# A decode-and-prefill layer with expert lookup: second tile finished during the last V pages, first choice ahead of the sample, last query weights in a home of their own

### What is the reference?

```python
def layer(l, x, c, mixer):
    sh1, sc1, g1, sh2, sc2, g2 = jnp.split((jax.nn.silu(c) @ w_ada[l] + b_ada[l])[:, None, :], 6, axis=-1)
    ...
    attn, mem, new_state = mixer(*parts)
    mixed = jnp.concatenate([attn * beta_attn[l], mem * beta_mlstm[l]], axis=-1).astype(x.dtype)
    x = layer_norm(ALPHA * x + g1 * (mixed @ w_out[l]), ln1_g[l], ln1_b[l])
    h2 = (standardize(x) * (1.0 + sc2) + sh2).astype(x.dtype)
    f = peer(h2.reshape(-1, D_MODEL), w_query[l], sub_keys[l], expert_u[l], expert_v[l]).reshape(x.shape)
    x = layer_norm(ALPHA * x + g2 * f, ln2_g[l], ln2_b[l])
    return x, new_state

def peer_rows(h, w_query, sub_keys, expert_u, expert_v):
    R = h.shape[0]
    qry = (h @ w_query).astype(jnp.float32).reshape(R, PEER_HEADS, 2, PEER_KEY_DIM // 2)
    half = jnp.einsum('rpsd,snd->rpsn', qry, sub_keys.astype(jnp.float32))
    half_s, half_i = lax.top_k(half, PEER_TOPK)
    ...
    best_s, best_j = lax.top_k(cand_s, PEER_TOPK)
    idx = jnp.take_along_axis(cand_i, best_j, axis=-1)
    g = jax.nn.softmax(best_s, axis=-1)
    act = jax.nn.gelu(jnp.einsum('rd,rpkd->rpk', h, expert_u[idx]).astype(jnp.float32))
    return jnp.einsum('rpk,rpkd->rd', (g * act).astype(h.dtype), expert_v[idx])
```

### What was edited?

- TensorE makes the whole output product of tile 1 (`y_rows(1, ...)`) before the last four V page groups, with one page group inside each half. `norm2(1)` on VectorE starts then, and the last values and the sample's rows are worked in between its two norms.
- The first two query products of tile 0 use a first 1 MB piece of the query weights, which is loaded when the ring's third quarter is free. They and the first scores come before the sample's output product. The first choice (`topk(0, ...)`) stands ahead of `norm2(2)`; `rows_picked(0)` moves into the first dots. The sub-keys are loaded and transposed earlier.
- All eight query products that come from the ring are made for tile 0 first, and then for tile 1 and the sample in a second pass.
- GpSimd makes the sample's two reciprocal roots between the first gathers. The first V gathers are written later: four at the end of unit 0, four more during unit 1.
- The last 2 MB of query weights go to `WQ_LAST`, free columns of `mod` and `ra`, and no longer wait for the third block's use. The sample's partial products `YP` move from `lt` and `w` to `r1`.

```diff
 def v_col(s):
 
-    return (UR + (s + UR // 2) % UR) * DM
+    return (UR + s) * DM
...
+        FIRST_BANK = [0, 2] + [4 + c % 2 for c in range(6)]
...
-        YP = LT[:, 512:1024], W2[:, 0:N]
+        YP = [R1[:, 4096 + N * e:4096 + N * (e + 1)] for e in range(2)]
...
-        SLOT = [0, 1, 2, 3] + [n % 2 for n in range(4, BQ)] + [3, 2]
+        SLOT = [0, 1, 2, 3] + [n % 2 for n in range(4, BQ)] + [2, 3]
         WQ_LATE = MOD[:, 0:4 * DM]
+        WQ_LAST = [MOD[:, 4 * DM:6 * DM], RA[:, 3 * DM:5 * DM]]
...
+                if c == 10:
+                    q.wait_ge(sems("kv_used"), KQ + 16)
+                    load(SKN.rearrange("p (s d) -> p s d", s=2), A["sub_keys"].rearrange("o s n d -> (o n) s d"), "sk_in")
...
+            first = ring[:, SLOT[BQ], :].rearrange("p (k n) -> p k n", k=KT)
+            q.wait_ge(sems("kv_used"), 2 * KQ - 2)
+            load(first[:, :, 0:2 * P], w_q[:, :, 0:2 * P], "wq_first")
+            load(first[:, :, 2 * P:N], w_q[:, :, 2 * P:N], block_sem(BQ)[0])
             q.wait_ge(sems("kv_used"), 2 * KQ)
-            load(SKN.rearrange("p (s d) -> p s d", s=2), A["sub_keys"].rearrange("o s n d -> (o n) s d"), "sk_in")
-            for j in range(2):
-                weights(BQ + j, w_q, j)
+            weights(BQ + 1, w_q, 1)
             q.wait_ge(sems("h2_ready"), 2)
             load(SSHIFT, mods[0:NB, 3 * DM:4 * DM], "ln1_in")
...
-            q.wait_ge(sems("wq_used"), 1)
-            load(WQ_LATE.rearrange("p (k n) -> p k n", k=KT), w_q[:, :, 3 * N:4 * N], "wq_in")
+            q.wait_ge(sems("stored"), 16 * 12)
+            for e in range(2):
+                load(WQ_LAST[e].rearrange("p (k n) -> p k n", k=4), w_q[:, 4 * e:4 * e + 4, 3 * N:4 * N], "wq_last")
...
             q.wait_ge(sems("idx_ready"), 1)
             for k in range(UR):
                 gather_u(0, k)
+                if k in (2, 5):
+                    rsqrt(2)
             for k in range(UR, PK):
                 gather_u(0, k)
-                if k > UR:
-                    gather_v(0, k - UR - 1)
-            gather_v(0, UR - 1)
+                if k >= PK - 3:
+                    gather_v(0, k - PK + 3)
+            gather_v(0, 3)
             for n in range(LAST - 1):
                 q.wait_ge(sems("idx_ready"), n + 2)
                 for k in range(PK):
                     gather_u(n + 1, k)
-                    if n or k >= UR:
+                    if n == 0 and k < UR // 2:
+                        gather_v(0, UR // 2 + k)
+                    elif n or k >= UR:
                         gather_v(n, k)
...
-            def values_between(k):
-
-                if k == 5:
-                    values()
-
-            values()
+            def page_at(at):
+
+                def between(k):
+                    if k == at:
+                        values(1)
+                return between
+
             E.wait("kq_used", 2)
-            y_rows(1, 0, values_between)
-            y_rows(1, 1, None, range(0, 4))
-            values()
+            y_rows(1, 0, page_at(5))
+            E.op(y_rows(1, 1, page_at(0)), "y_mm")
+            values(4)
             h2_T(0)
             E.wait("smem_ready")
             for h in range(MH):
                 m = tr(bank[5][0:NB, h * P:(h + 1) * P], numS[:, h * 8:(h + 1) * 8])
             E.op(m, "smem_mm")
+            q.wait_ge(sems("sk_in"), 16)
+            for e in range(2):
+                m = tr(bank[7][:, e * P:(e + 1) * P], SKN[:, e * P:(e + 1) * P])
+            E.op(m, "tail_mm")
 
             E.wait("vo_ready")
             for e in range(2):
                 m = mm(bank[6][0:NB, :], cst[:, C_SUM + 8 * e:C_SUM + 8 * e + 8], VO[:, e, :],
                        start=(e == 0), stop=(e == 1))
             E.op(m, "gate_mm")
-            E.op(y_rows(1, 1, None, range(4, KT)), "y_mm")
-            q.wait_ge(sems("sk_in"), 16)
-            for e in range(2):
-                m = tr(bank[4][:, e * P:(e + 1) * P], SKN[:, e * P:(e + 1) * P])
-            E.op(m, "tail_mm")
-
...
+            def queries(c, to, cols):
+
+                for k in range(KT):
+                    if c < 12:
+                        w, at = (ring[:, SLOT[BQ + c // 4], :] if c < 8 else WQ_LATE), k * N + c % 4 * P
+                    else:
+                        w, at = WQ_LAST[k // 4], k % 4 * N + c % 4 * P
+                    m = mm(to[:, cols], w[:, at:at + P], HTv[:, k, cols],
+                           start=(k == 0), stop=(k == KT - 1))
+                E.op(m, "tail_mm")
+
+            E.wait("h2T_out")
+            q.wait_ge(sems("wq_first"), 16)
+            for c in range(2):
+                queries(c, bank[FIRST_BANK[c]], slice(0, P))
+            E.wait("h2T_out")
             E.wait("smem_ready")
-            E.wait("h2T_out", 2)
             mix_T(2, 4)
+            q.wait_ge(sems("q_out"), 2)
+            scores(0)
             E.wait("mixT_out")
             for j in range(2):
                 E.op(sample_parts(bank[6 + j], ring[:, SLOT[BO + j], :]), "tail_mm")
...
+            h2_T(1)
             block_in(BQ)
-            for c in range(4):
-                if c >= 2:
+            E.wait("h2T_out")
+            for c in range(2, 8):
+                if c == 4:
+                    pick_rows(0)
+                    block_in(BQ + 1)
+                if c >= 4:
                     q.wait_ge(sems("q_out"), c - 1)
-                queries(c, bank[4 + c % 2], slice(0, P))
-                if c == 1:
-                    q.wait_ge(sems("q_out"), 2)
-                    scores(0)
-            q.wait_ge(sems("q_out"), 4)
-            h2_T(1)
-            scores(1)
-            E.wait("h2T_out")
+                queries(c, bank[FIRST_BANK[c]], slice(0, P))
+                if c == 4:
+                    q.wait_ge(sems("q_out"), 4)
+                    scores(1)
+            q.wait_ge(sems("q_out"), 8)
             h2_T(2)
             E.wait("h2T_out")
             for c in range(8):
-                if c == 4:
-                    block_in(BQ + 1)
                 if c >= 4:
-                    q.wait_ge(sems("q_out"), c + 1)
-                queries(c, bank[Q_BANK[c]], slice(P if c < 4 else 0, R))
+                    q.wait_ge(sems("q_out"), c + 5)
+                queries(c, bank[Q_BANK[c]], slice(P, R))
                 if c % 4 == 3:
                     used()
                     q.sem_inc(sems("v_slot_free"), UR // 2)
-                if c == 3:
-                    pick_rows(0)
 
             def late_queries(c):
 
-                if c % 4 == 0:
-                    q.wait_ge(sems("wq_in"), 16 * (c // 4 - 1))
-                q.wait_ge(sems("q_out"), c + 3)
+                if c == 8:
+                    q.wait_ge(sems("wq_in"), 16)
+                if c == 12:
+                    q.wait_ge(sems("wq_last"), 32)
+                q.wait_ge(sems("q_out"), c + 7)
                 queries(c, bank[Q_BANK[c]], slice(0, R))
-                if c == 11:
-                    E.sync()
-                    q.sem_inc(sems("wq_used"), 1)
...
                 weights_T(n)
+                if n == 0:
+                    q.wait_ge(sems("q_out"), 14)
...
 
+            def first_query_out(c):
+
+                E.wait("tail_mm")
+                E.op(a.activation(QT[:, c // 2, c % 2, :], bank[FIRST_BANK[c]][:, 0:P], ACT.Copy), "q_out")
+
...
                     E.wait("tail_mm")
-                    E.op(a.activation(SKT, bank[4][:, 0:256], ACT.Copy), "h2T_out")
+                    E.op(a.activation(SKT, bank[7][:, 0:256], ACT.Copy), "h2T_out")
+                    for c in range(2):
+                        first_query_out(c)
                 E.wait("tail_mm")
                 for k in range(KT):
                     m = a.activation(HTv[:, k, r0:r0 + rows], bank[b0 + k // 4][:, (k % 4) * rows:(k % 4 + 1) * rows],
...
                     E.op(a.activation(QT[:, h:h + PH + 2:PH + 1, e, :], new[:, 0:SEQ].rearrange("p (t r) -> p t r", t=2), ACT.Copy))
                 for j in range(2):
                     E.op(a.activation(QT[:, PH, e, 64 * j + h * NB:64 * j + (h + 1) * NB], new[:, SEQ:R], ACT.Copy), "q_out" if j else None)
 
-            for c in range(4):
-                E.wait("tail_mm")
-                E.op(a.activation(QT[:, c // 2, c % 2, :], bank[4 + c % 2][:, 0:P], ACT.Copy), "q_out")
             h2T_out(1)
+            for c in range(2, 6):
+                first_query_out(c)
             h2_to_bank(0)
+            for c in range(6, 8):
+                first_query_out(c)
+            h2T_out(2)
             best(0)
-            h2T_out(2)
             for c in range(8):
                 query_out(c)
 
...
-            def norm2(t):
+            def norm2(t, between=()):
 
                 E.wait("y_mm")
...
                     step(v.tensor_scalar(var, var, EPS, None, ALU.add), "var_ready")
+                    if between and turn == 0:
+                        between[0]()
```

(119 more changed lines are left out.)

### What does the profiler show before the change?

One profiled execution on the slowest core, in us unless ns is written; L12 is line 12 of the kernel. 1 busy time (PEld: TensorE's weight loads), 2 busy tenths in 40 slices (PEclk: granted clock), 3 DMA queues, 4 the chain that ended last, 5 costly groups with the idle time before them and its releaser, 6 DMA issues.

```text
span 1113.8 us, 10117 instructions
## 1 busy us (share of the span) xinstructions
PE 857.8 (77%) x3007; PEld 312.1 (28%) x3007; DVE 750.7 (67%) x1708; ACT 101.3 (9%) x320; POOL 629.0 (56%) x608
## 2 busy tenths in 40 slices
PE   2799994687797964987888777777777777777776
PEld 0565633243422463322232111111111111111111
DVE  2367888444575679876675867776877766776754
ACT  0111112371100110000000000000000000000000
POOL 0045556940000037677677677777677777777772
PEclk9899996698899987899999899999999999999998
DMA  9979999689999559999999999999999999999995
GB/s 323 389 266 373 387 393 374 234 320 354 336 348 378 203 193 410 360 410 406 408 409 410 409 409 409 410 410 409 410 410 410 410 409 410 409 409 409 406 408 203
DMA packets 141629, 413.21 MB, mean 371 GB/s; under 512 B 14900, under 2 KB 21977, under 8 KB 138477
## 3 DMA queue, kind: packets, MB, share of 16 engines
q0 software_dynamic: 76608, 278.97, 63.2%
q1 hardware_dynamic: 49844, 110.13, 27.3%
q10 hardware_dynamic: 15122, 23.47, 6.0%
HBM read 406.18 MB, written 6.37 MB: 370 GB/s over the span
## 4 chain that ended last, share of the span: by engine, by line
DMA 39%; POOL 21%; DVE 12%; PE 11%; issue 9%; SPq 6%; ACT 2%; ACTq 0%; POOLq 0%; DVEq 0%; PEldq 0%
POOL ring L585 17%; DMA ring<-in_expert_v,vidx 15%; DMA ring<-in_expert_u,idx 12%; DMA ring<-in_cache_k 6%; PE bank L649 5%; PE bank L652 5%; SPq L462 4%; DVE ring L1913 4%; DMA ring<-in_cache_v 3%; DMA ring<-in_w_ada 3%; SPq L457 2%; DVE ra L1572 1%; POOL ht L551 1%; POOL mod L549 1%; PE bank L660 1%
## 5 line engine op out<-in xcount | busy, mean ns | idle before, releaser
L652 PE MATMUL bank<-ring,mix 128*32 128x512 f32 (+1 forms) x1088 | 460.7, 605 | 129.3 <-DMA ring<-in_expert_v,vidx 121.6
L1913 DVE CUSTOM_DVE_ANT_0 ring<-ring,bank 128x1024 f32<-128x1024 f32 x256 | 311.5, 1218 | 165.3 <-DMA ring<-in_expert_u,idx 163.9
L585 POOL DMA_INDIRECT ring<-in_expert_u,idx x264 | 251.2, 951 | 107.6 <-issue 63.8
L585 POOL DMA_INDIRECT ring<-in_expert_v,vidx x256 | 243.1, 950 | 85.0 <-issue 59.6
L652 PEld LDWEIGHTS bank<-ring,mix 128*32 128x32 f32 (+1 forms) x1088 | 88.7, 109 | 465.1 <-DMA ring<-in_expert_v,vidx 288.4
L541 POOL TENSOR_TENSOR ra<-ra 128x1024 f32<-128x1024 f32 x32 | 75.1, 2347 | 87.7 <-DVE ra L1572 87.7
L529 POOL TENSOR_TENSOR small<-small 128x1 f32<-128x1 f32 (+1 forms) x9 | 6.0, 670 | 167.8 <-DVE small L1823 141.1
L649 PE MATMUL bank<-ht,ring 128*128 128x264 f32 (+2 forms) x448 | 93.3, 371 | 8.0 <-ACT ht L1380 4.7
L1572 DVE TENSOR_TENSOR ra<-ring,bank 128x2048 f32<-128x2048 f32 x32 | 73.1, 2287 | 36.5 <-PE bank L649 19.5
L649 PE MATMUL bank<-ring,ht 128*128 128x512 f32 (+1 forms) x240 | 84.2, 630 | 2.5 <-ACT ht L1402 1.5
L649 PEld LDWEIGHTS bank<-ht,ring 128*128 128x128 f32 x448 | 79.3, 201 | 22.3 <-issue 5.7
(11 more groups left out here) (335 smaller groups left out, 730.5 us busy)
## 6 DMA issues: line engine op xcount, KB each, us to landing
ring<-in_cache_k SPq DMA_DIRECT2D x128, 256.0 KB, 8.6
ring<-in_cache_v SPq DMA_DIRECT2D x128, 256.0 KB, 6.1
ring<-in_w_ada SPq DMA_DIRECT2D x10, 2048.0 KB, 11.2
ring<-in_w_in ACTq DMA_DIRECT2D x5, 2048.0 KB, 14.8
ring<-in_expert_u,idx POOLq DMA_INDIRECT x264, 13.2
ring<-in_w_in SPq DMA_DIRECT2D x2, 2048.0 KB, 20.4
ring<-in_w_ada ACTq DMA_DIRECT2D x2, 2048.0 KB, 10.7
ring<-in_w_out SPq DMA_DIRECT2D x2, 2048.0 KB, 12.3
```

The lines of the kernel that those rows point to most:

```text
L585: nc.gpsimd.indirect_dma_start(ring_t[:, to:to + DM], None, table, bass.IndirectOffsetOnAxis(index[:, at:at + 1], 0)).then_inc(sems(f"{rin ...
L652: return nc.tensor.matmul(out, lhsT, rhs, start=False, stop=False, skip_group_check=True)
L1913: E.op(v.tensor_tensor_reduce(out=u, in0=u, in1=h2, scale=1.0, scalar=0.0, op0=ALU.mult, op1=ALU.add, accum_out=w[:, k:k + 1]), "u_slot_free")
```

### How fast was the old version?

| | before |
|---|---|
| median of 3 runs | 1117.0 us (1115.68 to 1117.97) |
| profiled execution | 1115.76 us |
| its span | 1113.8 us |
| PE busy | 857.8 us (77%) |
| DVE busy | 750.7 us (67%) |
| POOL busy | 629.0 us (56%) |
| ACT busy | 101.3 us (9%) |
| DMA moved | 413.21 MB, mean 371 GB/s |

### What did the forecast say?

The prediction took DMA, at 409 GB/s from the first gather on, as the bound. A 12 us lead by the second choice plus 3 us for the last query weights gave 15 us, so 1102 us, range 1096 to 1110.

### Did it help?

Run time went down by 1.7%.

| | before | after |
|---|---|---|
| median of 4 runs | 1116.4 us (1115.7 to 1118.0) | 1097.3 us (1095.9 to 1098.6) |
| ratio, 95% interval | | 0.9827 (0.9809 to 0.9844) |
| span of the profiled execution | 1113.8 us | 1096.7 us |
| PE / DVE / POOL busy | 857.8 / 750.7 / 629.0 us | 859.5 / 750.3 / 634.4 us |
| DMA moved | 413.21 MB, mean 371 GB/s | 413.21 MB, mean 377 GB/s |

The account below looks back on a forecast made before the run.

Parts of the forecast that it names:

- DMA as the bound: From the first gather on, DMA bounds at 409 GB/s (500 to 800 us); the gather stream's start and kept lead count.
- Start of the choice and of the stream: On VectorE and GpSimd: first choice at 379 us, first gather at 388.5, about 18.5 us earlier; first dot about 399.5.
- Not all of the lead stays: Between first and second choice: sample's norm delays dots, only eight gathers fit ahead, next eight at 1.8 us; lead 12 us.
- The last weights: Last 2 MB of query weights, some 5 us of DMA, move from the saturated stretch into earlier slack; 3 us counted.
- The sum of 12 and 3 us: Lead of 12 us by the second choice plus 3 us for the last query weights: 15 us, so 1102 us.
- The strongest way to be slower: GpSimd's in-order queue holds gathers behind the sample's reciprocal roots, V slots free later, steady stream starts later: about 1120 us.

### Why was the prediction right?

The forecast was 1102 us (1096 to 1110) and faster with a chance of 0.93; the kernel took 1097.3 us, against 1116.4 before.

**The main cause.** The second half of this kernel is a stream of gathers at 409 GB/s, with which DMA is full. The end lies a fixed number of bytes behind the point where DMA fills up. Before, DMA moved only 209 GB/s between 360 and 420 us, as VectorE had to finish tile 1 and the sample before it could choose the first experts. The change fills this hole to 327 GB/s. That is 7.1 MB more, or 17.3 us at 409 GB/s; a fuller DMA from 420 to 470 us adds 3.2 us, and the stage before 360 us, which varies from profile to profile, takes back 2.6. Together they are 17.8 us, against 17.1 us between the two profiled spans. Over eight kernels, the bytes moved by 470 us gave the span within 0.9 us. The largest single part is the order on VectorE: with tile 1's norm put back behind the last pages and the sample's norm put back ahead of the first choice, and all else as changed, the kernel took 1106.7 us, 9.4 us of the 19.1 us lost. Counted in the profiles to the end from VectorE's last values (its first step behind the last V pages), which leaves out what the stage before varies by, it is 11.1 of 18.4 us. So this order carries half to three fifths of the gain, and not more. In the kernel with both put back the rest came in two places: a lead over the kernel before, gather by gather, that rose by 3.0 us at the first reuse of V slots, and by 5.3 us between the 89th and the 185th gather, past the point (517 us) at which the kernel before loads the last query weights into the full stretch. The new places of the output product and the query products were not undone one by one.

**DMA as the bound, right.** The prediction said that only the start of the stream and its lead count (how much earlier the same gather goes out than before), from 409 GB/s in the steady part. That held to the end: the lead was 17.0 us at the 185th gather and 17.0 at the 528th, the last. GpSimd is a bound close behind: back to back, it issued gathers every 1.25 us (from 412.49 to 418.76 us in the changed kernel), against 1.28 us for each between 500 and 800 us. The Trainium skill, in "DMA: Bandwidth & Descriptors", "Where 436 GB/s comes from", puts the ceiling of the ports at 435 GB/s. The 409 GB/s of this trace lie below it and agree with it. The same section says that for transfers from HBM the HBM side binds, at about 358 GB/s; the page gives that as a core's share when both cores of a pair stream. This kernel runs on one core and took 409 GB/s from 470 to 1040 us, nearly all of it from HBM, and the measurement decides.

**Start of the choice and of the stream, right.** Forecast were the first choice at 379 us, the first gather at 388.5 and the first dot at 399.5; measured were 379.12, 388.59 and 400.92. The 1.4 us missed at the first dot are for the most part GpSimd's reciprocal roots between the gathers: VectorE waited 0.55 and 0.52 us for them inside the sample's norm. The prediction does not say why the first dot keeps 15 of 18.5 us although a norm of 11.3 us now stands ahead of it. The trace does: before, VectorE had stood idle there for 6.85 us, until TensorE had picked the rows for the V gathers.

**Not all of the lead stays, right in size, half right in reason.** The forecast was a lead of 12 us by the second choice, and 12.3 us were measured at the 23rd gather. Gathers 9 to 14 went out 1.78 us apart, as forecast (1.8). The reason given, that the sample's norm and the query products now stand between the first choice and the dots, holds for the issue of the gathers. It isn't what a next change could win back: with the second half of that norm left out the first dot came 3.6 us sooner after the pages, and the kernel took 1097.9 us, no less than 1097.3; counted from the last values to the end it was 0.8 us less. DMA was full from about 406 us, and gathers landed 12.8 us after their issue in place of 9.9.

**The last weights, right but rough.** I counted 3 us, out of 5 us of DMA, for moving 2 MB from the full stretch to the slack ahead of it. With these weights loaded late again, as before, into the columns of the third block once that has been used, the kernel took 1099.6 us, so their new home is worth 2.3 us. The lead rises 4.5 us where the load is no longer, and loses 2 us where it now is, since the early choice had filled most of that slack: it left room for 3.2 us of DMA, and the weights need 5.1. The Trainium skill, in "DMA: Bandwidth & Descriptors", "Issuing engines are not separate DMA queues", says that DMAs issued by different engines interleave on the same 16 DMA engines. The trace agrees: beside the weights, which SyncE issues, GpSimd's gathers took 9.9 us to land, and 6.5 us without them.

**The term that was missing.** The sum of 12 and 3 us was 2 us short of the profiled spans and 4 us short of the medians. The prediction has no term for the first reuse of V slots. Before, GpSimd waited 3.63 us there for TensorE, and DMA fell to 297 GB/s between 450 and 460 us, 2.7 us of stream. After, it waits 2.34 us and DMA stays at 408 to 410 GB/s between 440 and 460 us. The lead rises there by 1.3 us, and by 2.7 us in the kernel with the weights loaded late. No run takes this term out by itself; its size is read from the traces. The sum that the runs support is 12.3 us of lead, 2.7 for this stall and 2.3 for the weights, 17.3 us against 17.1 between the spans. The 2 us between spans and medians are within the scatter of the runs (2.3 and 2.7 us between the highest and lowest).

**The strongest way to be slower, not met.** It was that GpSimd, in order, would hold gathers behind the sample's roots, and that V slots would come late. The roots cost little: the eighth gather went out at 400.38 us, 11.8 us after the first, and the first dot began at 400.92 us. The V slots did not come late: TensorE's query products that free the first four ended at about 411.5 us, against 412.9 before. But the stream now comes to them earlier, so V gathers in their old places would hold it up, and the change avoids this by writing them later. With their old order the first V gather stood 6.54 us in GpSimd's queue, and the kernel took 1102.3 us, 5 us more but far from the 1120 us that the prediction gave for this case.

### What carries over to other kernels?

When a kernel ends in a stream that fills DMA, count the bytes moved before the stream is full: what fills a hole ahead of it comes off the end, and what only issues sooner into full queues mostly does not (0.8 of 3.5 us here). Such gains need not add up: the two moves on VectorE cost 10.0 and 6.2 us by the medians when undone one by one, and 9.4 us when undone together. Part of that gap is the stage before, which varies; counted from the last values it is 7.2 and 5.9 us against 11.1. When a queue that works in order starts earlier, check which slots its next entries need, and write those entries later that would otherwise stop it.

### What was not expected?

- A load put in an idle stretch of DMA stopped being free once another part of the change had filled most of the stretch: 2 MB cost 2 us there, 5.1 us being their time at 409 GB/s.
- The stage before the change varies by more than some of the effects: the last values came between 363.3 and 369.8 us in the profiles of the changed kernel and its six variants, and the code up to there was the same on TensorE. Times were therefore compared from that point. What makes this stage vary was not looked into.
- With the sample's norm first, the first dot stood 7.63 us behind the choice for a copy on ScalarE, and 8.65 us with both moves undone; the order of outputs on ScalarE fits only the early choice. The kernel before had a wait of 6.85 us in the same place, for TensorE. Part of what these two kernels lose can therefore be this wait, and not the gathers' later start. How much was not measured by itself.
